# Loading the first third of the output weights after the second sequence's pages instead of before them

### Which function is being tuned?

```python
def layer_forward(x, pos, p, ret_s0, ret_chunk, attend):
    h = rmsnorm(x, p['norm_w'])
    z = h @ p['w_in']
    q_r, k_r, v_r, g_r, q_lat, c_raw, kpe_raw, g_a = jnp.split(z, _split_points(), axis=-1)
    ...
    o_r, s_new = retention_scan(q_r, k_r, v_r, ret_s0.astype(jnp.float32), ret_chunk)
    o_r = head_groupnorm(o_r, p['ret_gn_w']).reshape(b, t, RET_WIDTH).astype(x.dtype) * jax.nn.silu(g_r)
    ...
    o_a = attend(qn, qp, c, kpe, p).reshape(b, t, MLA_WIDTH) * jax.nn.silu(g_a)
    y = jnp.concatenate([o_r, o_a], axis=-1) @ p['w_out']
    return x + y, c, kpe, s_new.astype(x.dtype)
```

### Which lines change?

The wait for the state's store and the four transfers into `wout0` move, on SP alone, from ahead of the pages of sequence 1 to behind the old residual rows, just ahead of `wout1`. The wait for the barrier stays where it was. The buffers, sizes and all waits of the other engines stay the same; ACT still splits group 0 inside the first sequence.

```diff
@@ -501,9 +501,6 @@
             sp.dma_start(ret_p[L:L + 1, 0, :, :, :].rearrange("l h k e -> k (l h) e"),
                          S[:, :, :]).then_inc(state_out, 16)
             sp.wait_ge(stage, 4 * (2 * L + 2))
-            sp.wait_ge(state_out, 16 * (L + 1))
-            for k in range(4):
-                sp.dma_start(wout0[:, k, :, :], w_out_t[L][:, 2 * k:2 * k + 2, 0:N0]).then_inc(wout0_in, 16)
             load_seq(1, 1, None)
 
 
@@ -519,6 +516,9 @@
             sp.dma_start(z[:, 0:S_TILE, 0:D], old_p).then_inc(xold_in, 16)
             sp.dma_start(z[0:ST, S_TILE, 0:D], old_s).then_inc(xold_in, 16)
 
+            sp.wait_ge(state_out, 16 * (L + 1))
+            for k in range(4):
+                sp.dma_start(wout0[:, k, :, :], w_out_t[L][:, 2 * k:2 * k + 2, 0:N0]).then_inc(wout0_in, 16)
             for k in range(4):
                 sp.dma_start(wout1[:, k, :, :], w_out_t[L][:, 2 * k:2 * k + 2, OG[1]:OG[2]]).then_inc(wout1_in, 16)
             with sp.Fori(1, NB // 2) as i:
```

### Where does the old version spend its time?

One profiled execution on the slowest core, in us unless ns is written; L12 is line 12 of the kernel. 1 busy time (PEld: TensorE's weight loads), 2 busy tenths in 40 slices (PEclk: granted clock), 3 DMA queues, 4 the chain that ended last, 5 costly groups with the idle time before them and its releaser, 6 DMA issues.

```text
span 1258.6 us, 26097 instructions
## 1 busy us (share of the span) xinstructions
PE 1220.8 (97%) x8624; PEld 1126.8 (90%) x8624; DVE 725.8 (58%) x1322; ACT 527.4 (42%) x1377; POOL 436.8 (35%) x632
## 2 busy tenths in 40 slices
PE   5999999998999999999999999999989999999998
PEld 4999995767999999999999999767779999999998
DVE  5445646665666666666463474556546666666652
ACT  4221324534655555553341122353446555555520
POOL 1014035441544454541011220554324544454400
PEclk9999999999999999999999999999999999999999
DMA  9331104102462232220743130320044433222021
GB/s 319 109 106 55 54 1 107 52 1 73 142 188 74 79 83 80 74 57 7 251 131 108 54 107 1 89 70 1 15 142 143 128 85 84 74 74 82 23 70 51
DMA packets 127906, 108.41 MB, mean 86 GB/s; under 512 B 45682, under 2 KB 123635, under 8 KB 127795
## 3 DMA queue, kind: packets, MB, share of 16 engines
q1 hardware_dynamic: 127794, 107.08, 28.4%
HBM read 96.12 MB, written 10.91 MB: 85 GB/s over the span
## 4 chain that ended last, share of the span: by engine, by line
PE 83%; issue 7%; DVE 3%; POOL 2%; ACT 2%; POOLq 1%; DVEq 1%; DMA 0%; ACTq 0%
PE ps L977 30%; PE ps L562 7%; PE ps L563 7%; PE ps L564 7%; PE ps L954 5%; PE ps L648 3%; PE ps L1006 3%; PE ps L572 2%; PE ps L573 2%; PE ps L986 2%; PE ps L804 1%; PE ps L827 1%; POOL rstat L2166 1%; PE ps L805 1%; PE ps L661 1%
## 5 line engine op out<-in xcount | busy, mean ns | idle before, releaser
L2000 DVE TENSOR_REDUCE kss<-ksq 128x8 f32<-128x1024 f32 x128 | 156.0, 1219 | 180.2 <-ACT ksq L1486 180.2
L562 PE MATMUL ps<-w_hi,hT_hi 128*128 128x408 f32 (+2 forms) x704 | 242.9, 345 | 0.0
L1486 ACT ACTIVATE ksq<-ps 128x544 f32<-128x544 f32 x256 | 159.9, 625 | 195.9 <-PE ps L977 195.3
L563 PE MATMUL ps<-w_lo,hT_hi 128*128 128x408 f32 (+2 forms) x704 | 239.9, 341 | 0.0
L564 PE MATMUL ps<-w_hi,hT_lo 128*128 128x408 f32 (+2 forms) x704 | 239.3, 340 | 0.0
L977 PE MATMUL ps<-wq_hi,cT_hi 128*128 128x272 f32 x1024 | 224.3, 300 | 0.0
L2336 POOL TENSOR_TENSOR krs<-kss_t,cst 128x8 f32<-128x8 f32 x128 | 209.2, 1634 | 19.0 <-issue 2.6
L977 PE MATMUL ps<-wq_lo,cT_hi 128*128 128x272 f32 x1024 | 212.4, 289 | 0.0
L977 PE MATMUL ps<-wq_hi,cT_lo 128*128 128x272 f32 x1024 | 212.4, 289 | 0.0
L977 PEld LDWEIGHTS ps<-wq_lo,cT_hi 128*128 128x128 f32 x1024 | 161.5, 189 | 0.0
L977 PEld LDWEIGHTS ps<-wq_hi,cT_lo 128*128 128x128 f32 x1024 | 161.3, 189 | 0.0
(11 more groups left out here) (202 smaller groups left out, 1996.2 us busy)
## 6 DMA issues: line engine op xcount, KB each, us to landing
ckv<-in_cache_ckv SPq DMA_DIRECT2D x256, 128.0 KB, 2.0
raw<-in_w_in SPq DMA_DIRECT2D x64, 408.0 KB, 4.4
kp<-in_cache_kpe SPq DMA_DIRECT2D x256, 32.0 KB, 1.8
S<-in_state_ret SPq DMA_DIRECT2D x8, 512.0 KB, 6.0
out<-S SPq DMA_DIRECT2D x8, 512.0 KB, 3.2
wout<-in_w_out SPq DMA_DIRECT2D x8, 344.0 KB, 4.5
z<-in_w_out SPq DMA_DIRECT2D x8, 340.0 KB, 10.2
raw<-in_w_out SPq DMA_DIRECT2D x8, 340.0 KB, 4.5
```

What stands on the lines that cost most here:

```text
L562: pe.matmul(out, a_hi, b_hi, start=first, stop=False)
L563: pe.matmul(out, a_hi, b_lo, start=False, stop=False)
L1486: act.activation(ksq[:, q % 2, j, :].rearrange("p (s c) -> p s c", s=2), ps[:, 1 + 2 * j:3 + 2 * j, 0:CUT], ACT.Square).then_inc(kk_sq, 1)
L2000: dve.tensor_reduce(kss[:, hs, 2 * k:2 * k + 2, :], ksq[:, q % 2, :, c0:c0 + HW].rearrange("p j (h k) -> p j h k", h=H), AX.X, ALU.add).th ...
```

### How fast was the old version?

| | before |
|---|---|
| time of the profiled execution | 1260.41 us |
| its span, first to last instruction | 1258.6 us |
| around the span | 1.81 us |
| PE busy | 1220.8 us (97%) |
| DVE / ACT / POOL busy | 725.8 / 527.4 / 436.8 us |
| chain that ended last, share of PE | 83% |
| mean granted TensorE clock | 0.996 of full |
| transfers, mean | 86 GB/s |

### Faster or slower?

Change in run time: +5.6%.

The changed kernel takes 1332.08 us (median of 4, 1331.55 to 1333.04), the kernel before 1261.01 us in the same comparison (median of 4, 1259.77 to 1261.93). The ratio is 1.0565, 95% interval 1.0546 to 1.0583. That is 71.1 us more, where 69.9 were forecast.

What follows compares the result with a forecast made beforehand. PE, busy for 97% of the span, was taken as the bound. Stalls of 34.3 + 32.4 = 66.7 us plus 3.2 us for the clock made 69.9 us over 1260.41 us: 1330.3 us, range 1323 to 1336.

Steps and rivals of the forecast that it cites:

- The mechanism: In both layers' first sequence ACT waits for all four transfers, PE stands behind it; the whole 66.7 us enters the span.
- Other signs: In the trace: ACT idle 32 to 34 us, PE 35.6 and 33.7, old rows issued at 346.4 and 998.7.
- All that follows on SP comes earlier: On SP's queue, pages, clears and old rows come 4.07 us earlier in layer 0 and 4.05 in layer 1.
- I take its landing from `wout1`'s: Behind the old rows, wout0 lands 14.3 and 14.2 us after their issue, at 360.7 and 976.95.
- Layer 1's stall: At layer 1's first quarter ACT waits from 944.54 until the landing at 976.95: 32.4 us.
- The clock: After each stall PE restarts at a reduced clock: 1.6 us per restart, 3.2 us for two.
- Rival A: On SP's queue wout0 overtakes the old rows; waits of 28.5 and 26.7 us, 1318.8 us in all; chance 0.06.
- C: At sequence 1's start page loads decide, so earlier pages give up to 8.1 us back: 1252.3 us; chance 0.01.
- D: In the first sequence the stall does nothing, as PE has other work: within 0.2% (2.5 us); chance 0.01.
- Rival B: SP stays held until 318.59 and restarts cost 2.9 us each: 76.8 us more, 1337.2 us; chance 0.08.

Runs made afterwards that it cites:

- experiment two: Three kernels, reader left in the first sequence, with the wait and wout0 transfers at three places between old and new: 1271.26, 1310.57 and 1320.03 us.
- wout_q0: Against the kernel before, the wait and four wout0 transfers moved behind only the first 8 page transfers of sequence 1, reader unmoved: 1271.26 us.
- late_new: The changed kernel, with ACT and DVE splitting group 0 in the last sequence instead of the first: 1262.16 us, ratio 1.0007 to the kernel before.
- late_old: The kernel before, its SP order kept, with ACT and DVE splitting group 0 in the last sequence instead of the first: 1261.23 us, ratio 0.9997.

### Why was the prediction right, and where its terms were off?

- **The mechanism held.** ACT stands at the first quarter in both layers until the fourth transfer lands, PE stands with it, and nothing gives it back. The restart chain from ACT's copy to PE's transposes takes 4.48 us (361.23 to 365.71) against 4.50 (326.44 to 330.94): the stall goes into the span undiminished, as predicted from the earlier trace rows. The first copy came at 361.23, inside the 358 to 363 that were named. Other signs were missed, by the terms below: ACT's idle times were to be 32 to 34 us and were 34.52 and 35.34, PE's 35.6 and 33.7 and were 35.96 and 36.78, and the old rows of layer 1 were issued at 1002.51 instead of 998.7.
- **"All that follows on SP comes earlier" by 4.07 and 4.05 us: mis-sized.** The old rows were issued at 348.39, not 346.44, in layer 0. The state's store was issued 0.71 us later than in the run before, the first page came 3.18 us after it where 2.82 were reckoned, and one page issue took 1.31 us instead of 0.33. In layer 1 the store lies 32.86 us ahead of the rows, where 30.66 were reckoned; three issues there took 0.91, 0.64 and 1.43 us. Such long issues wander from run to run; their cause stays open.
- **"I take its landing from `wout1`'s", 14.3 and 14.2 us after the old rows: too long.** It was 12.84 and 13.35. The two errors of layer 0 nearly cancel: that its stall was 34.64 against 34.3 is luck.
- **Layer 1's stall was 35.47, not 32.4.** SP's 2.2 us more and 0.85 us less for the landing explain 1.35 of the 3.1. For 1.5 of the other 1.7 the prediction had no term: it said that everything outside the two stalls keeps its length, but decode's first pair ran at full clock this time, so ACT arrived 1.5 us earlier against SP than in the trace before, and waited for longer. In the span this cancels against the 1.51 us that the fast pair saved.
- **The clock, 1.6 us per restart: 2.59 and 1.37 measured.** The sum, 3.96 against 3.2, lies within the bounds (0 to 5.8) taken from the earlier trace rows. Both restarts were slow, as the sum took them to be. In the kernels of experiment two it was 1.5 to 2.4 us each.
- **The total is closer than its terms.** The stalls were put 3.4 us too low and the clock 0.8. Against this 1.5 us came back in layer 1's first pair, and the difference of the medians is 1.7 us smaller than that of the two profiled executions. So 69.9 against 71.1 owes part of its closeness to luck; against the profiled executions it is 2.8 us short.
- **Rival A**, that `wout0` overtakes the rows, fell: moving it ahead of the rows saved 12.1 us, and behind them it lands about 5 us later after its issue. **Rivals C and D** fell with the stall. **Rival B** had the wrong reason. SP wasn't held until 318.59; in the changed kernel it reads sequence 1's first page number at 317.22, directly after the state's store, and issues the first page at 319.91. Nor did the restarts cost 2.9 us each.

### What carries over to other kernels?

A load is late when its reader is early: before moving one, find the first instruction that waits for it, which may stand far ahead of where the data is used, and look what is queued behind that instruction. What is put ahead of a load in an issue queue costs its issue time, even if nobody wants it yet (about 0.8 us per page transfer here, with the reading of the page numbers: 39.3 us for 24 transfers in each of two layers), and a large one also delays the landing. When such a queue sets the end of a stall, what the other engines lose ahead of it costs nothing, and what they gain brings nothing. The position that a load frees matters too: here moving the bulky loads out of the way of the next pages, together with a later reader, gave 0.3%.

### What did the runs show of the hardware?

- After a stall of 3.65 us on PE in `wout_q0` the granted clock was at half, and the pair that followed took 1.5 us longer. In `late_new` it was at half (0.50 from 370 to 372) after PE's wait of 3.09 us; in `late_old`, after waits of 1.30 and 1.36 us, the transposes took 0.65 and 0.66 us, as at full clock.
- The first pair of decode runs at half clock in some executions and at full in others, with the same idle times of 0.73 and 1.36 us ahead of it: 3.78 or about 5.3 us.
- SP's four issues of `wout1` took 4.32 and 4.91 us in the changed kernel, behind the rows and `wout0`, against 2.21 us in the earlier trace rows. In every run in which the rows and `wout0` stand directly ahead of them they took 3.46 to 5.19 us; in those in which `wout0` had been issued ahead of sequence 1's last pages or directly behind them, 2.15 to 2.42 us. Why isn't shown.
